# Compression inputs ahead of the head folds, compressed scores and products stacked high beside low

### Which function is being tuned?

```
z = rmsnorm(x) @ w_in + b_in          # gates, q/k/v of two attentions, a short convolution
y_a = fox_attention(fq, fk, fv, ff) @ w_br_a      # 8 heads in 4 pairs
y_c = nsa_attention(...) @ w_br_c                 # 8 heads in 2 groups
# in nsa_attention:
blk = groups(t)[:, :, cmp_idx]        # windows of 32 tokens, 16 apart
k_cmp, v_cmp = gelu((blk + pe) @ w1) @ w2         # 31 compressed keys and values
pc = masked_softmax(q @ k_cmp * scale - slopes * dist_c)
o_c = pc @ v_cmp                      # compressed branch
o_s, o_w                              # selected and window branch, full causal here
out = g0 * o_c + g1 * o_s + g2 * o_w
...
x = x + mix @ w_o;  x = x + (silu(conv(u)) * v) @ w_down;  return rmsnorm(x)
```

### What was edited?

The compression inputs of the second group (the values) are written before the fold of the last fox pair's two heads, and no longer after it. Compressed keys stand high beside low in one tile, so that a query tile gives both products in one matmul of 128 columns, and the low queries add one of 64 columns. Compressed probabilities are written twice beside each other, so that their transpose has 128 rows, high above low. The compressed values stand in 128 rows as well, and the product needs one matmul for each of the two heads. VectorE adds the two halves of the compressed scores in two steps. The scores of the second local branch are issued in another order.

```
@@ scores
+                t3 = ((0, 3, (4, 0)), (1, 3, (2, 0)))
+                t2 = ((0, 2, (1, 0)), (1, 2, (3, 0)))
+                t1 = ((0, 1, (0, 0)), (1, 1, (0, P_LEN[1])))
+                t0 = ((0, 0, (1, P_LEN[2])), (1, 0, (3, P_LEN[2])))
...
-                qk((0, 1), 3, {0: (4, 0), 1: (2, 0)})
-                qk((0, 1), 2, {0: (1, 0), 1: (3, 0)})
-                if saved is not None:
-                    pe.wait_ge(o_saved, saved)
-                    qk((0,), 1, {0: (0, 0)})
-                qk((0, 1), 0, {0: (1, P_LEN[2]), 1: (3, P_LEN[2])})
-                pe.wait_ge(a1_scored, pair + 1)
-                qk((1,), 1, {1: (0, P_LEN[1])})
+                else:
+                    qk(t3)
+                    qk(t2[:1])
+                    pe.wait_ge(o_saved, saved)
+                    qk(t1[1:], half_scored)
+                    qk(t0[:1])
+                    qk(t2[1:])
+                    pe.wait_ge(half_scored, pair + 1)
+                    qk((t0[1], t1[0]))
@@ compression
-            pe.wait_ge(gelu_done, 3)
+            pe.wait_ge(gelu_done, 5)
-                mm = pe.matmul(O[0:64, 64 * g:64 * g + 64], hid_v[:, g, :], w2v[:, :], start=True, stop=True)
+                mm = pe.matmul(O[:, 64 * g:64 * g + 64], hid_v[:, g, :, :].rearrange("p d c -> p (d c)"), w2v[:, :], start=True, stop=True)
@@ nsa_pair, TensorE
-                    mm = mm3(O[:, 64 * t:64 * t + 64], (q_hi[:, toks], q_lo[:, toks]), (kc_hi[:, :], kc_lo[:, :]), True, True)
+                    pe.matmul(O[:, P128 * t:P128 * t + P128], q_hi[:, toks], kc[:, :, :].rearrange("p s c -> p (s c)"), start=True, stop=False)
+                    mm = pe.matmul(O[:, P128 * t:P128 * t + 64], q_lo[:, toks], kc_hi, start=False, stop=True)
...
-                for part, c_pt in enumerate((c_pt_hi, c_pt_lo)):
-                    for a, to in enumerate((O, S[0])):
-                        rows = slice(32 * a, 32 * a + 32)
-                        pe.matmul(to[:, :], vc[rows, :], c_pt[rows, :], start=part == 0, stop=False)
+                for a, to in enumerate((O, S[0])):
+                    pe.matmul(to[:, :], vc[:, a, :], c_pt[:, :], start=True, stop=False)
@@ VectorE, fox_pair and after it
                     group_rows(0, C_PEK, cols1)
+                    group_rows(1, C_PEV, cols2)
                 halves = ((O, slice(0, 64), slice(64, P128)), (S[0], slice(64, P128), slice(0, 64)))
...
             fox_pair(PAIRS - 1, True)
-            group_rows(1, C_PEV, cols2)
@@ VectorE, nsa pair
-                dve.scalar_tensor_tensor(c_p[:, :, :, :].rearrange("p t a c -> p (t a c)"), O[:, 0:256], SCALE,
-                                         c_bias[:, :, :, :].rearrange("p t a c -> p (t a c)"), ALU.mult, ALU.add).then_inc(c_step, 1)
+                dve.scalar_tensor_tensor(cp_t, c_o[:, 1, :, :], SCALE, c_bias[:, :, :, :].rearrange("p t a c -> p t (a c)"),
+                                         ALU.mult, ALU.add).then_inc(c_half, 1)
+                dve.wait_ge(c_half, i + 1)
+                dve.scalar_tensor_tensor(cp_t, c_o[:, 0, :, :], SCALE, cp_t, ALU.mult, ALU.add).then_inc(c_step, 1)
...
-                dve.tensor_tensor(cp, cp, c_sum[:, :, :].rearrange("p t (a o) -> p (t a) o", o=1).to_broadcast([P128, 2 * QT, CMP_LEN]),
-                                  ALU.mult).then_inc(c_ready, 1)
+                for d in range(2):
+                    dve.tensor_tensor(c_d[:, :, d, :].rearrange("p t (a c) -> p t a c", a=2), c_p[:, :, :, :],
+                                      c_sum[:, :, :].rearrange("p t (a o) -> p t a o", o=1).to_broadcast([P128, QT, 2, CMP_LEN]),
+                                      ALU.mult).then_inc(c_ready, 1)
```

More of the change, by code:

```diff
@@ L200, in hybrid_block @@
         c_mask = sb("c_mask", [P128, QT, 2, CMP_LEN], F, att)
-        c_pad = sb("c_pad", [P128, QT + 1, 2, CMP_LEN], F, att)
-        c_p = c_pad[:, 0:QT, :, :]
+        c_p = sb("c_p", [P128, QT, 2, CMP_LEN], F, att)
+        c_d = sb("c_d", [P128, QT, 2, 2 * CMP_LEN], F, att)
         c_mx = sb("c_mx", [P128, QT, 2], F, att)
@@ L205, in hybrid_block @@
         pad_c = sb("pad_c", [P128, 32], F, att)
[L206 to L210, removed]
+        c_pt = sb("c_pt", [P128, SEQ], R, att)
+        kc = sb("kc", [P128, 2, 2 * N_BLK], R, att)
+        kc_hi, kc_lo = kc[:, 0, :], kc[:, 1, :]
+        vc = sb("vc", [P128, 2, P128], R, att)
         cz = sb("cz", [P128, 2, HALF_R, CZ_W], F, att)
@@ L239, in hybrid_block @@
             w2v = sb("w2v", [HEAD_DIM, HEAD_DIM], F, s)
-            hid_v = sb("hid_v", [HEAD_DIM, 2, 2 * N_BLK], F, s)
+            hid_v = sb("hid_v", [HEAD_DIM, 2, 2, 2 * N_BLK], F, s)
         with ExitStack() as s:
@@ L309, in hybrid_block @@
         conv_hi = sem("conv_hi"); conv_lo = sem("conv_lo")
-        a1_scored = sem("a1_scored")
+        half_scored = sem("half_scored")
         scored = sem("scored")
@@ L344, in hybrid_block @@
         neg_pre = sem("neg_pre")
-        c_red = sem("c_red")
+        c_red = sem("c_red"); c_half = sem("c_half")
         eps_ready = sem("eps_ready")
-        N_CONST = 17
+        N_CONST = 16
         x_bank = [S[4], O, Z[0], S[3], S[0], S[1], S[2], Z[1]]
@@ L588, in _ @@
             pool.memset(mx2[:, :, :, :], -3e38).then_inc(consts, 1)
-            pool.memset(c_pad[:, QT:QT + 1, :, :], 0.0).then_inc(consts, 1)
             pool.memset(conv_t[:, 0:2], 0.0).then_inc(consts, 1)
             pool.memset(w2k[:, :, :], 0.0).then_inc(consts, 1)
-            pool.memset(hid_v[:, :, :], 0.0).then_inc(consts, 1)
+            pool.memset(hid_v[:, :, :, :], 0.0).then_inc(consts, 1)
             def split_lo_v2(n):
@@ L674, in scores, with qk @@
             def scores(kh, kl, pair, saved=None):
-                def qk(heads, i, place):
+                def qk(tiles, done=scored):
                     for part in range(3):
-                        for a in heads:
+                        for a, i, place in tiles:
                             rows, toks = slice(64 * a, 64 * a + 64), slice(P128 * i, P128 * i + P128)
-                            bank, col = place[a]
+                            bank, col = place
                             mm = pe.matmul(S[bank][:, col:col + P_LEN[i]], (q_hi, q_hi, q_lo)[part][rows, toks],
@@ L684, in qk @@
                             if part == 2 and i != 2:
-                                mm.then_inc(a1_scored if heads == (0,) else scored, 1)
-                if saved is None:
-                    qk((0,), 1, {0: (0, 0)})
-                qk((0, 1), 3, {0: (4, 0), 1: (2, 0)})
-                qk((0, 1), 2, {0: (1, 0), 1: (3, 0)})
-                if saved is not None:
-                    pe.wait_ge(o_saved, saved)
-                    qk((0,), 1, {0: (0, 0)})
-                qk((0, 1), 0, {0: (1, P_LEN[2]), 1: (3, P_LEN[2])})
-                pe.wait_ge(a1_scored, pair + 1)
-                qk((1,), 1, {1: (0, P_LEN[1])})
+                                mm.then_inc(done if i == 1 else scored, 1)
+                t3 = ((0, 3, (4, 0)), (1, 3, (2, 0)))
+                t2 = ((0, 2, (1, 0)), (1, 2, (3, 0)))
+                t1 = ((0, 1, (0, 0)), (1, 1, (0, P_LEN[1])))
+                t0 = ((0, 0, (1, P_LEN[2])), (1, 0, (3, P_LEN[2])))
+                if saved is None:
+                    qk(t1[:1], half_scored)
+                    qk(t3)
+                    qk(t2)
+                    qk(t0)
+                    pe.wait_ge(half_scored, pair + 1)
+                    qk(t1[1:])
+                else:
+                    qk(t3)
+                    qk(t2[:1])
+                    pe.wait_ge(o_saved, saved)
+                    qk(t1[1:], half_scored)
+                    qk(t0[:1])
+                    qk(t2[1:])
+                    pe.wait_ge(half_scored, pair + 1)
+                    qk((t0[1], t1[0]))
             def transposes(pair):
@@ L843, in nsa_pair @@
                 pe.wait_ge(consts, N_CONST)
-                pe.wait_ge(c_ready, i + 1)
+                pe.wait_ge(c_ready, 2 * i + 2)
                 for t in range(QT):
-                    mm = pe.transpose(O[:, P128 * t:P128 * t + P128],
-                                      c_pad[:, t:t + 2, :, :].rearrange("p t a c -> p (t a c)"), ident[:, :])
+                    mm = pe.transpose(O[:, P128 * t:P128 * t + P128], c_d[:, t, :, :].rearrange("p d c -> p (d c)"), ident[:, :])
                 mm.then_inc(c_t, 1)
@@ L1074, in _ @@
             for b, dst in enumerate(([(hid_k[:, :], slice(0, 2 * N_BLK))],
-                                     [(hid_v[:, g, N_BLK * g:N_BLK * g + N_BLK], slice(N_BLK * g, N_BLK * g + N_BLK)) for g in range(2)])):
+                                     [(hid_v[:, g, d, N_BLK * g:N_BLK * g + N_BLK], slice(N_BLK * g, N_BLK * g + N_BLK))
+                                      for g in range(2) for d in range(2)])):
                 act.wait_ge(hid_sum, 2 * b + 2)
@@ L1088, in _ @@
             act.wait_ge(cmp_done, 1)
```

(27 more changed lines are left out.)

### What does the profiler show before the change?

How to read it: one execution, slowest core, us unless ns; L and a number is a source line. 1 busy time by engine, 2 the same in 40 slices (tenths; PEclk the granted TensorE clock), 3 DMA queues, 4 the chain that set the end, 5 groups by cost and what they waited for, 6 DMA issues and landing times.

```text
span 928.9 us, 13704 instructions
## 1 busy us (share of the span) xinstructions
PE 910.2 (98%) x4448; PEld 759.5 (82%) x4448; DVE 495.3 (53%) x962; ACT 378.7 (41%) x655; POOL 377.2 (41%) x195
## 2 busy tenths in 40 slices
PE   6999999998999999999999999999999999999997
PEld 5888888887888888888888888888888888888885
DVE  4336464568366645656557687666666666500004
ACT  6445354353444542544533335333333333312125
POOL 4454444443233423324244443444444444444441
PEclk9999999998999999999999999999999999999999
DMA  6353333332121222222253332333333333332232
GB/s 188 97 140 100 96 96 98 100 91 69 46 69 52 86 68 68 68 67 68 68 159 93 88 91 71 110 90 91 106 97 90 92 109 92 114 104 100 91 114 91
DMA packets 145139, 86.56 MB, mean 93 GB/s; under 512 B 20672, under 2 KB 135758, under 8 KB 145110
## 3 DMA queue, kind: packets, MB, share of 16 engines
q1 hardware_dynamic: 144021, 85.88, 31.9%
q10 hardware_dynamic: 1088, 0.30, 0.1%
HBM read 84.04 MB, written 2.11 MB: 93 GB/s over the span
## 4 chain that ended last, share of the span: by engine, by line
PE 93%; DVE 4%; ACT 2%; issue 1%; POOL 0%; ACTq 0%; DVEq 0%
PE z_bank L646 23%; PE z_bank L648 23%; PE z_bank L647 23%; PE s_bank L646 3%; PE s_bank L648 3%; PE s_bank L647 3%; PE s_bank L682 3%; PE s_bank L702 3%; DVE cz L1400 1%; PE o_bank L721 1%; PE o_bank L646 1%; PE o_bank L647 1%; PE o_bank L648 1%; PE s_bank L722 1%; PE s_bank L721 1%; PE o_bank L722 1%
## 5 line engine op out<-in xcount | busy, mean ns | idle before, releaser
L557 POOL TENSOR_TENSOR w_lo<-raw,w_hi 128x1024 fp32r<-128x1024 f32 (+1 forms) x144 | 352.3, 2446 | 531.6 <-ACT w_hi L961 437.6
L646 PE MATMUL z_bank<-h_hi,w_hi 128*128 128x512 f32 x768 | 303.0, 395 | 0.1
L647 PE MATMUL z_bank<-h_lo,w_hi 128*128 128x512 f32 x768 | 299.9, 390 | 0.0
L648 PE MATMUL z_bank<-h_hi,w_lo 128*128 128x512 f32 x768 | 299.7, 390 | 0.0
L961 ACT ACTIVATE w_hi<-raw 128x1024 fp32r<-128x1024 f32 x117 | 123.4, 1055 | 176.7 <-PE z_bank L648 173.0
L646 PEld LDWEIGHTS z_bank<-h_hi,w_hi 128*128 128x128 f32 x768 | 144.8, 189 | 31.1 <-DVE g_c L1533 0.6
L648 PEld LDWEIGHTS z_bank<-h_hi,w_lo 128*128 128x128 f32 x768 | 144.6, 188 | 30.8
L647 PEld LDWEIGHTS z_bank<-h_lo,w_hi 128*128 128x128 f32 x768 | 144.9, 189 | 28.9
L1572 DVE SCALAR_TENSOR_TENSOR u_c<-u_t,cols,u_c 128x512 f32<-128x512 f32 x44 | 65.7, 1494 | 25.4 <-ACT u_c L1190 22.3
L970 ACT ACTIVATE p_f<-p_f,neg_mx 128x128 f32<-128x128 f32 (+1 forms) x96 | 52.6, 551 | 44.0 <-DVE neg_mx L1440 28.5
L1587 DVE TENSOR_TENSOR y_out<-s_bank,x_t 128x512 f32<-128x512 f32 x5 | 3.4, 689 | 106.6 <-PE s_bank L648 106.6
(11 more groups left out here) (314 smaller groups left out, 1321.0 us busy)
## 6 DMA issues: line engine op xcount, KB each, us to landing
raw<-in_w_in SPq DMA_DIRECT2D x112, 256.0 KB, 3.2
raw<-in_w_up SPq DMA_DIRECT2D x88, 256.0 KB, 3.1
raw<-in_w_down SPq DMA_DIRECT2D x42, 256.0 KB, 2.9
raw<-in_w_o SPq DMA_DIRECT2D x16, 256.0 KB, 3.2
x_in<-in_x SPq DMA_DIRECT2D x4, 512.0 KB, 5.4
f_bias<-cum_scratch SPq DMA_DIRECT2D x4, 512.0 KB, 4.4
raw<-in_w_br_a SPq DMA_DIRECT2D x8, 256.0 KB, 3.0
raw<-in_w_br_b SPq DMA_DIRECT2D x8, 256.0 KB, 3.3
```

The lines of the kernel that those rows point to most:

```text
L557: pool.tensor_tensor(w_lo[:, slot, 0:wide], raw[:, slot, 0:wide], w_hi[:, slot, 0:wide].bitcast(F), ALU.subtract) \
L646: pe.matmul(out, w[0], r[0], start=first, stop=False)
L647: pe.matmul(out, w[0], r[1], start=False, stop=False)
L648: return pe.matmul(out, w[1], r[0], start=False, stop=last)
```

### How long did it take before?

| what | number |
|---|---|
| median of three runs | 930.0 us (929.25 to 931.24) |
| time of the profiled execution, and its span | 930.6 us, 928.9 us |
| TensorE matmul busy | 910.2 us (98%) |
| VectorE, ScalarE, GpSimd busy | 53%, 41%, 41% |
| chain that ended last | TensorE 93%, VectorE 4%, ScalarE 2% |
| weight-tile matmuls of lines 646 to 648, mean length of one | 395, 390, 390 ns |

### Faster or slower?

New time over old: 0.9878, so faster.

The changed kernel takes 919.4 us (918.34 to 919.52) against 930.6 us before: a ratio of 0.9878, 95% interval 0.9866 to 0.989.

The account below looks back on a forecast made before the run. The prediction took TensorE, busy for 98% of the span, to set the time. Its terms, 7.3 - 0.8 + 1.8 + 1.4 - 0.4 = 9.3 us saved, gave 920.7 us, with a range of 917.5 to 925.0.

Parts of the forecast that it names:

- the wait for gelu: Behind the compression: TensorE arrives 7 us earlier while gelu's input still waits for scaled biases; about 0.8 us given back.
- the score order: Second local branch's scores in the attention pairs: the new order pairs fewer heads, a loss of 0.1 us a pair.
- wait and slow stretch in the compression: Compression, second sixteen matmuls and next tile: earlier inputs remove wait and tail, 3.6 + 1.8 + 1.9 = 7.3 us.
- compressed scores, 4 pairs: Attention pairs: of twelve short matmuls taking 1.36 us, eight remain, saving 0.45 us each pair, 1.8 us in all.
- compressed products, 4 pairs: Attention pairs: two full matmuls avoid the change of array shape, saving perhaps 0.35 us, 1.4 us in all.
- Why the inputs were late: Compression: VectorE began the second group's inputs only at 221.61, after the folds; begun at 218.7, ready near 222 us.
- The slower case: Attention pairs: VectorE's two more passes cause 0.8 us waits with 3.7 us tails, four times 4.5 us, near 939 us; slower 0.04.

### Why was the prediction right?

The main cause of the gain is that TensorE no longer stands still in the compression. In the kernel before it waited 3.6 us for the second group's inputs, and then worked at a granted clock of 0.50 until 234.8 us. With nothing but the writing of those inputs moved ahead of the folds, the kernel took 923.6 us instead of 930.1 us (ratio 0.993, 0.9914 to 0.9947), and in the traces the compression shrank from 17.55 to 10.08 us. The rest comes from the attention pairs: 238.0 us before, 233.7 us after. Of its two smaller gains the prediction had the sizes; two of its five terms failed, the wait for gelu and the score order, both on the side of too small a gain and together by 2.4 us, which the range could hold.

Term by term, as the prediction had them and as the traces show them:

| term | predicted, us | measured, us |
|---|---|---|
| wait and slow stretch in the compression | 7.3 | 7.4 |
| given back as a wait for gelu | -0.8 | 0.0 |
| compressed scores, 4 pairs | 1.8 | 1.8 (1.36 to 0.92 us each) |
| compressed products, 4 pairs | 1.4 | 1.3 (9.06 to 8.74 us each, with the tile ahead and the products behind) |
| new score order, 4 pairs | -0.4 | 1.2 |
| sum | 9.3 | 11.7 (11.2 by the medians) |

**The wait and its tail.** The prediction counted 3.6 us of wait, 1.8 us from sixteen matmuls that took 3.68 instead of 1.90 us, and 1.9 us from the slow start of the next tile. The step that carried it was to read the slow matmuls as a consequence of the wait. Two kernels with artificial waits at this place, after the change, show that: a wait of 2.5 us for GpSimd's weights, with VectorE as it was, brought the granted clock back to 0.50 and cost 1.8 us of slow work on top; a wait of 1.3 us cost 1.8 us as well. The artificial waits had shorter tails than the 3.9 us behind the wait of 3.6 us, and no run shows how the tail follows from the wait.

**The compressed products** were to gain by avoiding a change of array shape. The size was right (0.32 us a pair for 0.35); no run takes the two matmuls apart from their shape, so this cause is not shown.

**Why the inputs were late** was only half seen. The prediction put it on the folds ahead of them. With GpSimd held back until the inputs were written, and the folds left in front, the wait fell from 3.6 to 1.1 us. The folds made TensorE wait 1.1 us; they also pushed the adds under GpSimd's next split, where one add took some 2.7 us instead of 0.62 us and a copy 0.57 us instead of 0.17 us, and that made the other 2.5 us. Moving the inputs ahead of the folds takes them out of both. In this the prediction had some luck: it reckoned that inputs begun at 218.7 us would be ready near 222 us, which is 3.3 us for passes that had taken 5.3 us before, and gave no reason why they should be shorter. In the changed kernel they took 3.0 us (218.12 to 221.11 us), since GpSimd had nothing to do there.

**The wait for gelu did not come.** The prediction let TensorE arrive 7 us earlier and find gelu 0.8 us late. This step failed: the way from VectorE's first copy to the end of the last gelu became shorter too. Before, it took 3.1 us (228.95 to 232.07 us), 1.54 us of it a wait of VectorE for the sixteen slow matmuls; after, it takes 1.9 us. The row of the kernel before, and below it rows of the changed kernel:

```profile
230.72 0.23 DVE L1416 COPY hid_s<-s_bank 64x66 f32<-64x66 f32 x1 [1.54 <-PE s_bank L809]
```

```profile
228.28 0.37 DVE L1425 COPY hid_s<-s_bank 64x66 f32<-64x66 f32 x2
228.68 0.22 DVE L1428 TENSOR_TENSOR hid_t<-s_bank,hid_s 64x64 f32<-64x64 f32 x1
...
229.00 0.35 ACT L1087 ACTIVATE hid_k<-hid_t,hid_b 64x64 f32<-64x64 f32 x1 [4.71 <-DVE hid_b L1429]
229.25 0.94 ACT L1087 ACTIVATE hid_v<-hid_t,hid_b 64x32 f32<-64x32 f32 x4
...
230.09 0.63 PE L825 MATMUL s_bank<-hid_k,w2k 64*128 64x32 f32 x4
230.56 0.64 PE L830 MATMUL o_bank<-w2v,hid_v 64*128 64x64 f32 x4
231.12 0.50 PE L644 MATMUL z_bank<-h_hi,w_hi 128*128 128x512 f32 x1
```

The last gelu ends at 230.19 us and its product starts at 230.56 us. The margin is some 0.4 us, so it was near, but nothing of the 0.8 us came back.

**The score order had the wrong sign.** The step that failed was to count heads paired in the program: "the new score order pairs fewer heads". Pairs in the program are not what makes two matmuls run together here. In the changed kernel three matmuls of head 0 and, behind them in the program, three of head 1 start side by side, because they use different rows of the array. What costs time is a head whose rows stand empty, and the old order ended with six matmuls one after another. The score stage fell from 2.45 to 2.16 us in each pair; with the old order put back into the changed kernel it took 2.45 us again, and the four pairs 234.98 instead of 233.68 us.

**The slower case** was that VectorE's additional passes make TensorE wait in each pair. VectorE does 6.5 us more in all, and no wait of TensorE in a pair appears in the list after. That a wait of 0.8 us draws a tail of 3.7 us is not shown. A wait of 1.1 us in the compression had one of 3.5 us in one execution with GpSimd held back, and in another, to judge by its time and its mean granted clock of 0.999, at most some 1.4 us; and near the start of the changed kernel TensorE waits 0.93 us (for `h_lo`, until 13.95 us) with the granted clock at 1.00 throughout.

### What carries over to other kernels?

When the busiest engine waits even once, price the wait by the whole stretch until its matmuls are back at their usual length, not by the wait in the list: here 3.6 us of wait cost 7.4 us. Read this price in several executions, since it differed between those of one kernel. Ask of a late producer what else ran while it was late; one VectorE add and one copy beside GpSimd's passes made 2.5 us of the wait, the four folds ahead of the inputs by themselves 1.1 us. And order matmuls that use half of the rows by the work left for each half, so that both end together, and put the block that shares a bank with the other head early.

### What did the runs show of the hardware?

- Matmuls in different halves of the array's rows overlap although the program issues them three and three: 384 columns of head 0 and 256 columns of head 1 from 322.75 us on.
- A wait of TensorE of 1.1 us in the compression was enough, in one execution, for the granted clock to go to 0.50 behind it; a wait of 0.93 us near the start of the changed kernel left it at 1.00. The slow work did not follow the wait's length: 3.5 us behind 1.1 us, 1.8 us behind 1.3 us, 1.8 us behind 2.5 us, 3.9 us behind 3.6 us (the stage's length, less that without a wait, less the wait; one trace each). It is about half of the time that TensorE worked at 0.50: 6.8, 3.4, 3.4 and 7.8 us.
- The clock fell 1.2 us into the wait of 3.6 us, but 0.8, 2.1 and 1.4 us behind the end of the waits of 1.1, 1.3 and 2.5 us, while TensorE was working. What decides when it falls and how long it stays down remains open; all four waits stand in the same place, amid the 66-column matmuls of the compression, and no run tries another.
- A VectorE add with both inputs in SBUF took 2.7 us instead of 0.62 us when it met a GpSimd pass; passes with an input in PSUM kept their 0.69 us. A copy of 64x16 took 0.57 us instead of 0.17 us beside GpSimd's `iota`.
